# Layer 2's modulation computed by quarter blocks in layer 0's output stage, a reordered start, and the convolution's store issued ahead of the stream's reads

**Trace summary.** The page is one execution under the profiler, slowest core; times in us unless marked ns, Lnnn a source line. Parts: engine busy times, 40 slices in busy tenths (PEclk is TensorE's granted clock), DMA queues, the critical chain, the costliest instruction groups (busy, mean ns, idle before and its releaser), DMA issues.

```text
span 2301.6 us, 36465 instructions; the slowest of 8 cores (2240.5 to 2301.6 us)
## 1 busy us (share of the span) xinstructions
PE 1678.0 (73%) x11444; PEld 1066.0 (46%) x11444; DVE 1132.9 (49%) x2308; ACT 865.8 (38%) x1776; POOL 572.8 (25%) x607
## 2 busy tenths in 40 slices
PE   0577986987877847866676797978875866868755
PEld 0344553555544534443344454546652534544444
DVE  0233231556365745765675332415625665757753
ACT  0431112445454534544443321225434543636411
POOL 1013544322503103030000135552350303122000
PEclk9867788888988978988887798979888887979976
DMA  9417764335589789788865656742458898788543
GB/s 163 128 37 149 138 143 109 111 104 136 105 140 115 128 90 133 129 121 109 121 132 123 158 108 153 156 119 74 116 119 104 127 103 97 126 109 126 115 121 99
DMA packets 427722, 275.77 MB, mean 120 GB/s; under 512 B 329488, under 2 KB 407568, under 8 KB 419856
## 3 DMA queue, kind: packets, MB, share of 16 engines
q1 hardware_dynamic: 351168, 118.85, 32.5%
q0 software_dynamic: 26448, 95.22, 24.9%
q10 hardware_dynamic: 49920, 59.38, 8.0%
HBM read 207.79 MB, written 54.59 MB: 114 GB/s over the span
## 4 chain that ended last, share of the span: by engine, by line
PE 37%; DMA 25%; DVE 10%; issue 9%; ACT 7%; POOL 4%; SPq 4%; another core or an unknown queue 3%; ACTq 1%; DVEq 0%; POOLq 0%
DMA ARENA<-ARENA 16%; PE PS L958 6%; PE PS L1056 4%; PE PS L1035 4%; PE PS L1067 3%; DMA ud<-ARENA 3%; PE PS L1045 3%; PE PS L938 3%; PE PS L1003 2%; DMA GT<-od 2%; ACT SQ L1163 2%; DVE ARENA L1427 2%; DMA od<-ARENA 2%; PE PS L947 2%
## 5 line engine op out<-in xcount | busy, mean ns | idle before, releaser
L1307 ACT ACTIVATE ARENA<-PS,ST 128x896 bf16<-128x896 f32 (+1 forms) x296 | 291.2, 984 | 404.7 <-DMA ARENA<-ARENA 233.0
L1453 DVE TENSOR_REDUCE ST<-PS 128x1 f32<-128x896 f32 (+1 forms) x296 | 313.7, 1060 | 64.4 <-PE PS L1106 61.1
L1035 PE MATMUL PS<-GT,WB 128*128 128x256 bf16 (+3 forms) x1536 | 241.7, 318 | 13.3 <-DVE GT L1415 7.1
L958 PE MATMUL PS<-HT,WB 128*128 128x400 bf16 (+3 forms) x1152 | 247.5, 383 | 1.3 <-ACT HT L1182 1.3
L1104 PE MATMUL PS<-ARENA,IDB 128*128 128x384 bf16 (+1 forms) x296 | 101.6, 343 | 189.9 <-ACT ARENA L1307 141.0
L1056 PE MATMUL PS<-HT,WB 128*128 128x512 bf16 (+1 forms) x896 | 207.2, 378 | 1.1 <-ACT SQ L1286 1.1
L889 POOL DMA_DIRECT2D ARENA<-GT x256 | 138.9, 559 | 269.1 <-ACT GT L1241 261.3
L1035 PEld LDWEIGHTS PS<-GT,WB 128*128 128x128 bf16 x1536 | 159.8, 107 | 86.1 <-issue 23.1
L1126 PE MATMUL PS<-ARENA 128*128 128x256 bf16 (+1 forms) x608 | 103.0, 299 | 104.0 <-DMA ARENA<-ARENA 88.9
L1464 DVE TENSOR_SCALAR ARENA<-ARENA,ST 128x896 bf16<-128x896 bf16 (+2 forms) x424 | 160.9, 399 | 36.3 <-DVE ST L1459 1.4
L958 PEld LDWEIGHTS PS<-HT,WB 128*128 128x128 bf16 x1152 | 121.2, 106 | 121.0 <-issue 34.9
(11 more groups left out here) (104 smaller groups left out, 2779.7 us busy)
## 6 DMA issues: line engine op xcount, KB each, us to landing
WB<-ada_w POOLq DMA_DIRECT2D x24, 1024.0 KB, 12.0
ARENA<-GT POOLq DMA_DIRECT2D x176, 48.0 KB, 3.5
WB<-cab POOLq DMA_DIRECT2D x8, 1024.0 KB, 16.3
WB<-nwa POOLq DMA_DIRECT2D x8, 1024.0 KB, 10.0
WB<-nwb POOLq DMA_DIRECT2D x8, 1024.0 KB, 12.2
ARENA<-tm POOLq DMA_DIRECT2D x16, 480.0 KB, 6.4
ARENA<-xs SPq DMA_DIRECT2D x4, 1616.0 KB, 36.5
ARENA<-xs ACTq DMA_DIRECT2D x4, 1600.0 KB, 11.5
```

What stands on the lines that cost most here:

```text
L958: mm = tensor.matmul(PS(bank[0])[:, :nt], lhsT=WB[w % NWB][:, c, col0:col0 + 128], rhs=HT[:, c, t0:t0 + nt], start=(c == 0), stop=(c == NC ...
L1035: mm = tensor.matmul(PS(bank[0])[:, :nt], lhsT=WB[w % NWB][:, n, (m % 4) * 128:(m % 4 + 1) * 128], rhs=rhs, start=(n == 0), stop=(n == NCH ...
L1307: scalar.activation(out=P[u % 4][:, 0:x["nk"]], in_=ps[:, 0:x["nk"]], func=AF.Exp, bias=STT[u % 4][:, 0:1], scale=1.0, accum_out=STT[u % 4 ...
L1453: vector.reduce_max(out=STT[u % 4][:, 0:1], in_=ps[:, 0:x["nk"]], axis=AX.X, negate=True).then_inc(*up("max", ("max", u)))
```

**Starting point.**

| | us |
|---|---|
| median of three runs | 2296.04 |
| profiled execution, device time | 2303.23 |
| its span, slowest core (core 1) | 2301.6 |
| spans of the 8 cores | 2240.5 to 2301.6 |
| PE busy | 1678.0 (73%) |
| DVE busy | 1132.9 (49%) |
| ACT busy | 865.8 (38%) |
| POOL busy | 572.8 (25%) |

**Reference program.**

```python
for i in range(DEPTH):                                   # 4
    shift, scale, gate = ada_params(c, ada_w[i], ada_b[i])   # silu(c) @ w + b, 3 x 1024
    h = rms_norm(x, norm_g[i]) * (1 + scale) + shift
    if i % 2 == 0:    # layers 0, 2: convolution branch
        a, b, z = split(h @ conv_w_in)
        u = depthwise_conv31(a * sigmoid(b)) + dw_b
        out = (silu(layer_norm(u)) * silu(z)) @ conv_w_out
    else:             # layers 1, 3: neighbourhood + context attention
        q, k, v, z = split(h @ na_w_in)
        out = (attention(q, k, v, cached k, v, rpb) * silu(z)) @ na_w_out
    x = x + gate * out
y = rms_norm(x, final_g)
```

**Change tried.**

1. Layer 2's modulation leaves layer 1. It is computed in 24 steps `adq` in layer 0's output stage, each for 128 of the 3072 outputs: a load of 128 x 1024 (512 KB float32) by POOL into one of two buffers AQ in ARENA (`adl`; from the third on it waits until PE has done the quarter two before), eight matmuls of two columns, one add on DVE. The steps are handed out two at a time behind each output step of the last two tiles; what is left follows behind layer 0's last step. The clearing of ARENA for layer 1 (`na0`) waits for the last of them. The weight's columns are laid out on the host so that a quarter is one run of 4 KB a row.
2. At the start POOL's first weight load waits for the first x tile, and its sixth for the third. The squares of tile ti + 2 come ahead of the scaling of tile ti + 1, and its sums between the two `glu` steps.
3. In the convolution stage SP issues the reads of stream n + 2 behind the store of the convolution n, and no longer waits for the stream's store ahead of it.

```diff
@@ order
-        self.ada = [(i, b) for i in range(DEPTH) for b in range(6)]
+        self.ada = [(i, b) for i in (0, 1, 3) for b in range(6)]
+    def quarters(self, j):
+        for q in range(2):
+            yield dict(k="adl", j=j, q=q)
+        for q in range(24):
+            yield dict(k="adq", j=j, q=q, bank=self.next_bank())
+            if q + 2 < 24:
+                yield dict(k="adl", j=j, q=q + 2)
@@ conv_layer, start
+                yield from itertools.islice(head, 1)
                 yield from itertools.islice(tail, 5)
                 if ti < 4:
                     yield self.glu_tile(i, 0, ti)
+                yield from head
                 yield from tail
-                yield from itertools.islice(head, 1)
                 if ti < 4:
                     yield self.glu_tile(i, 1, ti)
-                yield from head
@@ conv_layer, output stage
+        quarters = self.quarters(2) if i == 0 else iter(())
...
             if late:
                 for s in mixed(gates, outs):
                     yield s
-                    if s["k"] == "out" and s["m"] >= 2 and late:
-                        yield from late.pop(0)
+                    if s["k"] == "out":
+                        yield from itertools.islice(quarters, 2)
+                        if s["m"] >= 2 and late:
+                            yield from late.pop(0)
...
         yield from [x for y in late for x in y]
+        yield from quarters
@@ na_layer
                     fill = self.items(i, n + 1)
-                    if i == 1 and n < 6:
-                        fill.insert(len(fill) // 2, "ada")
@@ sp_program, ub
-                    sp.wait_ge(("ubw", i, n))
-                    if n >= 2:
-                        sp.wait_ge(("convdone", i, n - 2))
...
+                    if n < 2:
+                        read_stream(i, n)
@@ sp_program, ob
                     sync.dma_start(out=od_d[n % 2][:, 0:8 * w], in_=O8F[:, 0:8 * w]).then_inc(*up16("obw", ("obw", i, n)))
+                    if n + 2 < NCH:
+                        read_stream(i, n + 2)
                     sp.wait_ge(("obw", i, n))
@@ pool_program
+                    if idx == 0:
+                        po.wait_ge(("xl", -1, 0))
+                    elif idx == NWB + 1:
+                        po.wait_ge(("xl", -1, 2))
+                elif k == "adl":
+                    j, q = s["j"], s["q"]
+                    if q >= 2:
+                        po.wait_ge(("adq", j, q - 2))
+                    pool.dma_start(out=AQ[q % 2], in_=WSRC["ada"][6 * j + q // 4][:, 1024 * (q % 4):1024 * (q % 4) + 1024]).then_inc(
+                        *up16("adl%d" % (q % 2), ("adl", j, q)))
                 elif k == "na0":
+                    po.wait_ge(("adq", 2, 23))
@@ pe_program
+                elif k == "adq":
+                    pe.wait_ge(("adl", j, q), ("sct",))
+                    bank_free(bank)
+                    for c in range(NCH):
+                        mm = tensor.matmul(PS(bank[0])[:, 0:2], lhsT=AQ[q % 2][:, 128 * c:128 * c + 128], rhs=SCT[:, c, :],
+                                           start=(c == 0), stop=(c == NCH - 1))
```

More of the change, by code:

```diff
@@ L420, in item @@
     def item(self, s):
-        if s["k"] not in ("vwin", "ada"):
+        if s["k"] != "vwin":
             s["bank"] = self.next_bank()
@@ L684, in build_program @@
         TL = [area(50304 + 1616 * k, 1616).bitcast(F32) for k in range(5)]
+        AQ = [area(a, 2048) for a in (12928, 29312)]
         DGF = area(77312, 10240)
@@ L741, in sp_program, with read_stream @@
             sp = Waiter(sync, S)
+            def read_stream(i, n):
+                w = stream_width(i)
+                sp.wait_ge(("ubw", i, n))
+                if n >= 2:
+                    sp.wait_ge(("convdone", i, n - 2))
+                src = ud_d[n % 2][:, 0:8 * w].rearrange("(g c) (s t) -> s c g t", g=8, s=8)
+                for q in range(8):
+                    sync.dma_start(out=U8F[n % 2][16 * q:16 * q + 16, 0:8 * w].rearrange("c (g t) -> c g t", g=8),
+                                   in_=src[q]).then_inc(*up16("u8_%d" % (n % 2), ("u8", i, n)))
             sync.dma_start(out=CV[:], in_=cvec_d).then_inc(*up16("cv", ("cv",)))
@@ L1567, in make_in_maps @@
     ident = np.eye(128, dtype=np.float32)
-    ada_w = np.stack([b for i in range(4) for b in _blocks(a["ada_w"][i])])
+    ada_w = np.stack([np.ascontiguousarray(b.reshape(128, NCH, 4, 128).transpose(0, 2, 1, 3)).reshape(128, 4096)
+                      for i in range(4) for b in _blocks(a["ada_w"][i])])
     cwi, nwi = a["conv_w_in"], a["na_w_in"]
```

36 lines of the change are left out of this document (27 added, 9 removed).

**Forecast.** No engine was taken to bound the whole, each stage having its own limit (chain of waits: PE 37%, DMA 25%). Terms -14 - 21 - 38 + 40 - 33 = -66 us, from the median 2296.0, gave 2230, range 2180 to 2285.

**Outcome.** The edit saved 3.4% of the run time.

The changed kernel takes **2230.8 us** (median of 4 runs, 2228.8 to 2273.2) where the kernel before took 2305.2 on the same chip. The ratio is **0.966, 95% interval 0.957 to 0.975**. The forecast was 2230, with 2180 to 2285; its 66 us were taken from 2296.0, the median before its fourth run. That the two agree is partly luck: the sum was good, but its two largest misses, SP's order in the convolution stages and layer 1, went in opposite directions.

A forecast was written before the change was run, and what follows sets the result against it.

The forecast's parts named there:

- What bounds the kernel: Whole kernel: no engine bounds it all, each stage has its own limit; a stage's gain is the kernel's gain.
- Start, first tile alone: Start: first x tile lands before the weight blocks, so `nsp` comes at 62 to 63 instead of 76.04; -14 us.
- Squares first: Loop over first tiles: ACT squares while PE computes `glu`, so both waits of a pass go; -21 us.
- Store ahead of reads: Both convolution stages: result's store beside the stream's, reads into GT earlier; -24 in layer 0, -14 in layer 2, -38 together.
- idle time stays: Convolution stages: the forecast would be wrong if PE's idle time, 40 and 35 us, stays; 16 and 21 expected.
- Quarters: Layer 0's output stage and end: each waits for its load, 5.3 us, delaying layer 1's first projection; +40 us.
- Layer 1 without six blocks: Layer 1: transposes lose the blocks' DMA time, 11 us in each of three stretches with V's copies; -33 us.
- no chain wait over 15 us: Layer 1, stretches with V's copies: expected sign that no chain wait exceeds 15 us, where one was 25.24.
- layer 1 gives nothing: Rival, layer 1: its transposes may be bound by themselves, so the -33 falls away; 2263 us, chance 0.20.
- slower by the quarters' round trip: Rival, layer 0's end: 12 round trips through two buffers cost +170 us; 2360 us, chance 0.06.
- quick quarters: Rival, layer 0's end: quarter loads land in 3.5 us like small copies, term +16; 2206 us, chance 0.12.
- the start doesn't do what it says: Rival, start: second and third tile still crawl, fourth is late; 10 us won instead of 35; 2255 us, chance 0.10.

The follow-up runs named there:

- e1: Changed kernel with layer 2's modulation put back into layer 1 as six blocks and the quarter loads taken out; 2239.6 us.
- e4: Changed kernel with the stream's reads back ahead of the conv store in both convolution stages; 2238.9 us.
- e5: Changed kernel without POOL's waits for the first and third x tile before its weight blocks; 2230.1 us.
- e6: Changed kernel with squares and their sums back behind the first projection and the norm's multiplies; 2262.8 us, no ratio, one of four timed runs undisturbed (2235.5).
- e2: Changed kernel without quarter loads, layer 2's shifts, scales and gates replaced by constants; 2183.7 us.

**Why the forecast held, step by step.**

- *What bounds the kernel* held: the stages moved by themselves, and those that were not touched stayed within a few us.
- *Start, first tile alone:* forecast -14, measured -10.4 at the place (-12 to -13 in e1 to e4, which have the same start). The step that failed is to count it beside the next term: in e5 it is worth 2 to 5 us, as the loads it delays come back as the fourth tile's wait. The prediction named that load, and took 4 off for it; it took 8.32 on the core shown.
- *Squares first:* -21 forecast, -24.3 measured, e6 confirms it.
- *Store ahead of reads:* -38 forecast, -24.0 measured, of which e4 gives -20.6 to the move. This term was mis-sized, and half of its mechanism failed. The prediction let the reads into GT follow at once and let PE's idle time fall to 16 and 21 us; it came to 34.5 and 32.6. PE's waits for these reads did not shrink in layer 0 (21.8 and 21.7 us), since the reads now wait behind the stream's store, and both are slow beside weight blocks. What the earlier store did take away is the wait for ACT's move into O8, which the forecast did not name apart. By its own criterion (idle time stays) this step came out nearer wrong than right.
- *Quarters:* +40 forecast, +43.6 measured, +42 by e2. A quarter lands in 4.3 us where the line through two rows had 5.3, some 2.5 us apart at the end where 2.9 was forecast; layer 1's first projection came 34.1 us behind the last output step, where some 30 were forecast. The Trainium skill, page "DMA: Bandwidth & Descriptors", section on the anatomy of one SWDGE transfer, states about 2.0 us and the bytes at 436 GB/s, by which the prediction's estimate for such a load is 3.2 us; the trace has 4.3 here, so the measurement decides.
- *Layer 1 without six blocks:* -33 forecast, -52.4 measured, -55 by e1 (-42 against cores 4 to 7 of the kernel before). The mechanism was the one named, in the stretches named; its size was taken from layer 3 scaled by units, 11 a stretch, where 15 to 16 were measured in each of three. The expected sign that no chain wait over 15 us be left there held in 22 of 24 cases (23 of 24 were over 15 before). The rest, 52 less 47 in these three, is within what layer 1 varies by.
- Sum: -14 short, -19 over, and small ones: -67 measured by stages, -66 forecast. With the experiments in place of the kernel before it is about the same: -35 for start and passes, -21 (e4), +42 (e2) and -55 (e1) make -69.
- *Rivals:* "layer 1 gives nothing" is refuted by e1, "slower by the quarters' round trip" by the 4.3 us, "quick quarters" by +43.6; "the start doesn't do what it says" was half right in its mechanism (a late fourth tile), not in its time.

**What to carry to other kernels.**

A wait that is taken away shows its worth only together with what it released: the first tile alone won 10 us at its place and gave 8 back. A load that must be waited for in order is priced by how early it is issued: on the slowest core PE waited 39 us for the loads of the 24 quarters when they stood two deep in two tiles, 13 two deep over six tiles, 3 four deep over six tiles and z, with the same bytes. And of a large load ask what else its queue has in flight: the same six blocks cost 55 us in one place, 29 to 39 in another, and 124 in pairs.

**What the hardware showed unexpectedly.**

- One 1 MB block beside transposes alone costs nothing measurable, one behind 32 small copies 18 us a stretch, two in a stretch without copies up to 49. The chain's longest wait for a transpose in a stretch with copies is 9.7 us without and 22.9 with such a block (medians).
- The Trainium skill, page "DMA: Bandwidth & Descriptors", section on queues, rings and completion order, says that each DMA engine serves the queues it has work for in turn, a packet at a time. The trace agrees, and shows what it means for the slower queue. SP's tile of 1.65 MB is squared at 14.64 us with the queues to itself and at 63.95 beside the blocks. From 20 to 40 us of the kernel before, the queues of POOL and SP (packets, MB, share of the 16 engines' time) stand like this:

```profile
q0 software_dynamic: 424, 3.10, 89.9%
q1 hardware_dynamic: 425, 0.52, 11.3%
```

The packets are equal in number; POOL's (q0) carry 7.3 KB each and SP's (q1) 1.2, so SP's tile gets a seventh of the bytes.

- Layer 0's conv stage had PE at a mean granted clock of 0.867 with SP's old order (e4), 0.885 changed and 0.938 without the six blocks, between its two levels of 1.2 GHz (0.5) and 2.4 (1.0); PE had waited 42.5, 34.5 and 17.9 us in it. For the same matmuls PE was busy 186.9 us in e4 and 184.1 changed, so 2.8 of the stage's 10.8 us went with the clock. The clock rose as PE's waits fell; what in them it follows no run separates.
